# Residual rows and expert scatters written straight to the output

## The chip, the cores and the metric

The kernel runs on one core of one Trainium2 chip. The metric is the device time of one execution in microseconds; the kernel before took 1955.67 us, the median of three runs (1955.59 to 1955.83). The changed kernel computes the same block.

## The reference

One encoder block over 1040 tokens (16 learned meta tokens ahead of 1024 sequence tokens) with 1024 channels. A mixer (differential attention and pooling) comes first; then an expert-choice mixture of 16 experts: each expert picks the 130 tokens with the highest affinity to it, meta tokens among them where they win, and the meta rows are dropped at the end.

```python
def _expert_choice_ffn(h, w_router, w_gate, w_up, w_down):
    cap = EXPERT_CAPACITY_FACTOR * L // N_EXPERTS                 # 130
    aff = jax.nn.softmax(jnp.einsum('bld,de->ble', h, w_router), axis=-1)
    gates, idx = lax.top_k(jnp.swapaxes(aff, 1, 2), cap)
    xg = jax.vmap(lambda hb, ib: hb[ib])(h, idx)
    a = jax.nn.silu(jnp.einsum('becd,edf->becf', xg, w_gate)) * jnp.einsum('becd,edf->becf', xg, w_up)
    y = jnp.einsum('becf,efd->becd', a, w_down) * gates[..., None]
    return jax.vmap(lambda ib, yb: jnp.zeros((L, D)).at[ib.reshape(-1)].add(yb.reshape(-1, D)))(idx, y)

    h = h + jnp.einsum('blm,md->bld', mix, w_out[l])
    h = h + _expert_choice_ffn(_rms(h, ln2_g[l]), w_router[l], w_gate[l], w_up[l], w_down[l])
    return h[:, N_META:]
```

## The kernel before

The program is written engine by engine; every engine runs its own list in order, and semaphores hold it where it needs another's result. The stages are: input norm and projections (to about 290 us of the span), attention and pooling (to about 550), output projection with the second norm and the router (to 672), the routing (to 721) and the experts (from 737).

In the output projection stage nine tiles of up to 128 token rows pass. For each, VectorE writes the residual row `h2` (L1237), and SyncE stores it to the DRAM tensor `sums` (L506) and the normalised row to `table` (L508). In the routing VectorE holds the affinities as 32 rows of 528 (two halves of the tokens for 16 experts), and finds the 136 largest of each row in 17 rounds of eight: maxima (L1263), their places (L1264), and a replacement by -1 (L1266). TensorE turns the two sorted halves against each other, and VectorE merges them into the token numbers `idx` (128 + 2 rows per expert) and the gates `gat` (L1272 to L1277).

Then the experts. GpSimd gathers an expert's 130 rows from `table` by `idx` (L633 and L635); TensorE transposes them in three steps (L1622, L1623), ScalarE takes them as `x_hl` and `x_bf` (L958, L959), VectorE forms the low part (L1320). Weights come in chunks of 2 MB into four buffers, issued by SyncE (L454); each chunk is two units. For a unit, ScalarE cuts the high part (`cut_hi`, L925), VectorE the low part (`cut_lo`, L1284), TensorE multiplies (`products`, L1648 to L1657, 32 products), ScalarE and VectorE add the parts (L934, L1291). Four units may lie ready; a chunk is loaded once the four-back chunk is cut low. An expert has eight chunks for gate and up and four for down; the down part of expert e is computed after the gate and up parts of expert e + 1. A finished expert is turned back by TensorE (L1637), scaled by the gates on ScalarE (L968, L970) and added to `sums` by two indirect DMAs of GpSimd that add in memory (L644 for 128 rows, L646 for two); each pair waits for the pair before. After the last pair SyncE copies `sums` without its 16 meta rows to the output:

```python
            sp.wait_ge(s_scat, 16 * E)
            sp.wait_ge(s_scatx, 16 * E)
            sp.dma_start(out[0], sums[META:L, :]).then_inc(s_out, 16)
            sp.wait_ge(s_out, 16)
```

At the start of the experts VectorE's order is: `idx`, the cuts of units 0 to 3, the three low parts of x of expert 0, and then per unit one sum and one cut.

Of the kernel before, what the change touches and what calls it, by code (L numbers as in the profile page):

```python
# [26 lines left out]
U32 = mybir.dt.uint32  # L27
# [5 lines left out]
P = 128  # L33
# [11 lines left out]
E = 16  # L45
# [79 lines left out]
C_EDGE = 3 * P  # L125
C_COS = C_EDGE + GROUPS * 16
C_SIN = C_COS + L
# [4 lines left out]
def constants():  # L132

    c = np.zeros((P, C_END), np.float32)
    p = np.arange(P)
    c[p, C_ID + p] = 1.0
    c[p, C_REV + P - 1 - p] = 1.0
    c[:, C_BLK:C_BLK + P] = (p[:, None] // DH == p[None, :] // DH) / DH
    c[:, C_ONE:C_ONE + P] = 1.0 / DV
    t = np.arange(L)  # L140
    for g, w in enumerate(WINDOWS):
        count = np.minimum(t + w // 2, L) - np.maximum(t - w // 2, 0)
        edge = (w / count).astype(np.float32)
        c[:, C_EDGE + 16 * g:C_EDGE + 16 * g + 8] = edge[:8]
        c[:, C_EDGE + 16 * g + 8:C_EDGE + 16 * g + 16] = edge[-8:]
    half = DH // 2
    freq = np.float32(10000.0) ** (-np.arange(half, dtype=np.float32) / np.float32(half))
    ang = t.astype(np.float32)[None, :] * freq[p % half][:, None]
    c[:, C_COS:C_COS + L] = np.cos(ang)
    c[:, C_SIN:C_SIN + L] = np.sin(ang) * np.where(p % DH < half, -1.0, 1.0)[:, None]  # L150
    return c


def block_kernel(nc, x, meta_tokens, ln1_g, w_in, q_norm_g, k_norm_g, lambda_q1, lambda_k1,
# [8 lines left out]
    with ctx:  # L163
# [78 lines left out]
        lost = tmp_r[:, 2500:2500 + 2 * E].rearrange("p (r e) -> p r e", r=2)  # L242
        step = tmp_r[:, 2600:2600 + 2 * E].rearrange("p (r e) -> p r e", r=2)

        raw = [at(f"raw{i}", i * 4 * SLOT, [KD, 512]) for i in range(RAW)]
# [41 lines left out]
        dv_mean = cst[:, C_ONE:C_ONE + P]  # L287
        edge = cst[:, C_EDGE:C_COS].rearrange("p (g c) -> p g c", g=GROUPS)
        poolw = sb("poolw", [P, GROUPS, P])
# [15 lines left out]
        idx = sb("idx", [P, 2, E], I32)  # L305
        gat = sb("gat", [P, 2, E])

        PS = ctx.enter_context(nc.psum_tensor("PS", [P, 8, 512], F32))

        def two_banks(b, rows=P):  # L310
# [38 lines left out]
                             "ids_tr", "both_ready", "turned", "route_ready"))  # L349
        s_rev = sem("s_rev")  # L350
        s_w = [sem(f"s_w{i}") for i in range(RAW)]
        s_gath, s_gathx, xg_tr, x_ready, xl_ready = (
# [5 lines left out]
        a_mul, a_low, y_tr, y_taken = (sem(n) for n in ("a_mul", "a_low", "y_tr", "y_taken"))  # L358
        s_scat, s_scatx, s_out = (sem(n) for n in ("s_scat", "s_scatx", "s_out"))

# [29 lines left out]
        def _(sp):  # L390
# [109 lines left out]
            for t in range(NT):  # L500
# [4 lines left out]
                sp.wait_ge(h2_ready, t + 1)  # L505
                sp.dma_start(sums[P * t:P * t + R, :], h2[t % 2][0:R, :]).then_inc(s_sums[t % 2], 16)  # L506
                sp.wait_ge(hn_ready, t + 1)
# [14 lines left out]
            sp.wait_ge(s_scatx, 16 * E)  # L522
            sp.dma_start(out[0], sums[META:L, :]).then_inc(s_out, 16)
            sp.wait_ge(s_out, 16)

        @block.gpsimd
        def _(pool):
# [110 lines left out]
            def scatter(e):  # L638

                if e:  # L640
                    pool.wait_ge(s_scat, 16 * e)
                    pool.wait_ge(s_scatx, 16 * e)
                pool.wait_ge(y_taken, 2 * e + 2)
                pool.indirect_dma_start(sums, bass.IndirectOffsetOnAxis(ap=idx[:, 0, e:e + 1], axis=0), y_sb, None,  # L644
                                        compute_op=ALU.add).then_inc(s_scat, 16)
                pool.indirect_dma_start(sums, bass.IndirectOffsetOnAxis(ap=idx[0:CAPX, 1, e:e + 1], axis=0), yx_sb, None,  # L646
                                        compute_op=ALU.add).then_inc(s_scatx, 16)

# [49 lines left out]
        def _(act):  # L698
# [262 lines left out]
            def take_y(e, rest):  # L961

                act.wait_ge(y_tr, 2 * e + rest + 1)
                if not rest:
                    if e:
                        act.wait_ge(s_scat, 16 * e)
                        act.wait_ge(s_scatx, 16 * e)
# [58 lines left out]
        def _(dve):  # L1026
# [249 lines left out]
            link(dve.tensor_tensor(step, step, lost, ALU.mult))  # L1276
            dve.tensor_tensor(idx[:], step, both[:, :, 0, :], ALU.add).then_inc(route_ready, 1)  # L1277


            def cut_lo(n):  # L1280
# [46 lines left out]
            def gate_up(e):  # L1327
                for n in range(2 * GC):
# [3 lines left out]
                    else:  # L1332
                        sum_up(e, 2 * q + s - 2)
                    ahead(2 * gate_up_chunk(e) + n)
                    if e == 0 and n in (2, 3):
                        take_x(1, n - 2)
# [13 lines left out]

            for n in range(CUT):
                cut_lo(n)
            for b in range(3):
                take_x(0, b)
            for e in range(E + 1):
                if e < E:
# [5 lines left out]
        def _(pe):  # L1362
# [248 lines left out]
            def x_transposes(e, b):  # L1611

                if b == 0:
                    pe.wait_ge(s_gath, 16 * e + 16)
                    pe.wait_ge(s_gathx, 16 * e + 16)
                    if e >= 3:
                        pe.wait_ge(y_taken, 2 * e - 4)
                if b == 2:
                    pe.wait_ge(xl_ready, 3 * e + 1)
# [41 lines left out]
            def gate_up(e):  # L1661
                pe.wait_ge(xl_ready, 3 * e + 3)
                for n in range(2 * GC):
                    products(2 * gate_up_chunk(e) + n, gate_up_group(e) + n, *x_of(e), True, True)
                    if e == 0 and n in (1, 2):
                        x_transposes(1, n - 1)
# [51 lines left out]
```

## Time and profile before

| | |
|---|---|
| median of three runs | 1955.67 us |
| profiled execution | 1961.55 us |
| its span | 1959.7 us |
| TensorE busy | 1781.2 us (91%) |
| VectorE busy | 1537.5 us (78%) |
| ScalarE busy | 1315.1 us (67%) |
| GpSimd busy | 976.4 us (50%) |
| mean granted TensorE clock | 0.953 |

All times below are microseconds from the start of the span of the profiled execution. Busy shares are means over the whole span; the stages differ much, so the stretches are read apart. In the rows, PE is TensorE, DVE VectorE, ACT ScalarE, POOL GpSimd, SP SyncE and SPq its DMA queue; an arrow in brackets behind a row says how long the engine was idle before and what ended that. Reading back from the end, the chain that ended last lies on TensorE for 60% of the span, on GpSimd and VectorE for 11% each.

### The profile page before, as it was taken

The page shows a single profiled execution, that of the slowest core. Times are in us where ns is not written, and L with a number is a line of the kernel's source. Part 1 is how long each engine was busy: PE and PEld are TensorE (multiplying, and loading weights), DVE is VectorE, ACT ScalarE, POOL GpSimd, SP SyncE. Part 2 cuts the span into 40 slices and gives each one's busy share as a digit, 9 for nine tenths or more (in the row PEclk, how much of TensorE's full clock was granted, in tenths as well). Part 3 has the DMA queues.
Part 4 walks back from the last instruction along what each step waited for, and adds up shares of the span by engine and source line. Part 5 has one row for each costly group of instructions (what it writes and reads, how often), then busy time and mean ns, then how long its engine had stood idle before and what let it go on. Part 6 is the DMA issues. An engine that isn't in the chain of part 4 may idle for free.

```text
span 1959.7 us, 37961 instructions
## 1 busy us (share of the span) xinstructions
PE 1781.2 (91%) x15794; PEld 1616.7 (82%) x15794; DVE 1537.5 (78%) x1561; ACT 1315.1 (67%) x1736; POOL 976.4 (50%) x579
## 2 busy tenths in 40 slices
PE   4999778999779619999999999999999999999994
PEld 3798756677645319999999999999999999999994
DVE  5128996888775487888888888888889889889892
ACT  5126666777633307778878878878878878778772
POOL 1045560000002106959568568578578577587471
PEclk7999988999879859999999999999999999999997
DMA  6022265440126517999999999999999999999994
GB/s 198 1 65 68 85 146 147 93 93 22 45 98 215 177 61 267 334 347 328 366 348 356 355 349 368 345 348 367 346 347 369 355 338 368 353 340 367 344 337 117
DMA packets 243322, 488.64 MB, mean 249 GB/s; under 512 B 9312, under 2 KB 28512, under 8 KB 242960
## 3 DMA queue, kind: packets, MB, share of 16 engines
q1 hardware_dynamic: 234064, 456.40, 65.4%
q0 software_dynamic: 9088, 29.83, 7.0%
q8 instruction: 125, 2.05, 0.4%
q14 instruction: 45, 0.37, 0.1%
HBM read 456.38 MB, written 34.01 MB: 250 GB/s over the span
## 4 chain that ended last, share of the span: by engine, by line
PE 60%; POOL 11%; DVE 11%; issue 8%; ACT 7%; DMA 2%; SPq 0%; DVEq 0%; ACTq 0%; POOLq 0%
PE PS L1657 13%; PE PS L1648 13%; PE PS L1651 6%; PE PS L1654 6%; POOL a_bf L670 4%; POOL act_f L669 3%; PE PS L1573 3%; PE PS L1416 3%; PE PS L1401 3%; PE PS L1492 3%; POOL a_hl L677 3%; PE PS L1440 3%; ACT w_hi L925 2%; DVE tmp_r L1130 2%; PE PS L1472 2%
## 5 line engine op out<-in xcount | busy, mean ns | idle before, releaser
L1284 DVE TENSOR_TENSOR w_lo<-raw,w_hi 128x2048 bf16<-128x2048 f32 x384 | 927.8, 2418 | 138.8 <-ACT w_hi L925 131.6
L925 ACT ACTIVATE w_hi<-raw 128x2048 fp32r<-128x2048 f32 x384 | 733.2, 1910 | 35.8 <-PE PS L1657 34.4
L669 POOL TENSOR_TENSOR act_f<-silu,up_s 128x260 f32<-128x260 f32 x128 | 199.8, 1561 | 299.8 <-issue 286.5
L1657 PE MATMUL PS<-x_hl,w_hi 128*128 128x260 f32 x2048 | 309.0, 293 | 0.0
L677 POOL TENSOR_TENSOR a_hl<-act_f,a_hl 128x260 fp32r<-128x260 f32 x128 | 294.9, 2319 | 26.5 <-ACT a_hl L948 26.5
L1648 PE MATMUL PS<-x_hl,w_hi 128*128 128x260 f32 x2048 | 290.9, 284 | 2.7 <-DVE x_hl L1320 1.2
L1648 PEld LDWEIGHTS PS<-x_hl,w_hi 128*128 128x128 f32 x2048 | 263.7, 189 | 3.6 <-DVE w_lo L1284 1.8
L1657 PEld LDWEIGHTS PS<-x_hl,w_hi 128*128 128x128 f32 x2048 | 260.3, 189 | 0.0
L670 POOL TENSOR_TENSOR a_bf<-silu,up_s 128x260 bf16<-128x260 f32 x128 | 228.7, 1786 | 0.0
L934 ACT ACTIVATE low_sum<-PS 128x260 f32<-128x260 f32 x320 | 123.3, 385 | 124.6 <-PE PS L1657 124.3
L1651 PE MATMUL PS<-x_bf,w_lo 128*128 128x130 bf16 x2048 | 164.4, 222 | 0.0
L1654 PE MATMUL PS<-x_bf,w_lo 128*128 128x130 bf16 x2048 | 161.1, 220 | 0.0
L1657 PE MATMUL PS<-a_hl,w_hi 128*128 128x260 f32 x1024 | 154.6, 293 | 0.0
L1648 PE MATMUL PS<-a_hl,w_hi 128*128 128x260 f32 x1024 | 145.9, 285 | 0.0
L1648 PEld LDWEIGHTS PS<-a_hl,w_hi 128*128 128x128 f32 x1024 | 131.3, 189 | 0.0
L1657 PEld LDWEIGHTS PS<-a_hl,w_hi 128*128 128x128 f32 x1024 | 131.0, 190 | 0.0
L1651 PEld LDWEIGHTS PS<-x_bf,w_lo 128*128 128x128 bf16 x2048 | 119.3, 98 | 12.9
L1654 PEld LDWEIGHTS PS<-x_bf,w_lo 128*128 128x128 bf16 x2048 | 129.8, 98 | 0.0
L653 POOL TENSOR_TENSOR out_r<-out_r,hp_r 128x1024 f32<-128x1024 f32 (+1 forms) x9 | 21.4, 2374 | 214.1 <-DMA hp_r<-sums 214.1
L1416 PE MATMUL PS<-hT_hi,w_in_hi 128*128 128x346 f32 (+1 forms) x288 | 98.9, 343 | 2.9 <-issue 2.9
L806 ACT ACTIVATE aT_hi<-PS 128x384 fp32r<-128x384 f32 (+1 forms) x108 | 49.5, 458 | 75.8 <-PE PS L1455 74.6
L1440 PE MATMUL PS<-stk 128*128 128x348 f32 (+1 forms) x432 | 89.7, 360 | 8.5 <-DMA stk<-parts 4.7
(180 smaller groups left out, 3074.9 us busy)
## 6 DMA issues: line engine op xcount, KB each, us to landing
raw<-in_w_gate SPq DMA_DIRECT2D x64, 2048.0 KB, 11.3
raw<-in_w_up SPq DMA_DIRECT2D x64, 2048.0 KB, 9.7
raw<-in_w_down SPq DMA_DIRECT2D x64, 2048.0 KB, 9.0
stk<-parts POOLq DMA_DIRECT2D x24, 520.0 KB, 9.7
w_raw<-in_w_in SPq DMA_DIRECT2D x12, 512.0 KB, 4.6
parts<-stage SPq DMA_DIRECT2D x16, 346.0 KB, 2.9
w_out_r<-in_w_out SPq DMA_DIRECT2D x2, 2048.0 KB, 20.5
sums<-out_half SPq DMA_DIRECT2D x16, 256.0 KB, 2.0
```

The costliest lines, as they stand in the source:

```text
L669: pool.tensor_tensor(act_f[u][:], gate[:], up_s[u][:], ALU.mult).then_inc(a_mul, 1)
L670: pool.tensor_tensor(a_bf[e % 2][:, fs, :], gate[:], up_s[u][:], ALU.mult).then_inc(a_mul, 1)
L677: pool.tensor_tensor(a_hl[e % 2][:, fs, CAP:2 * CAP], act_f[u][:], a_hl[e % 2][:, fs, 0:CAP].bitcast(F32), ALU.subtract).then_inc(a_low, 1)
L925: act.activation(w_hi[n % CUT][:], raw[g % RAW][:, :, 256 * u:256 * u + 256], ACT.Copy).then_inc(hi_ready, 1)
L934: act.activation(low_sum[g % 2][:], PS[:, b:b + 2, CAP:2 * CAP], ACT.Copy).then_inc(part_ready, 1)
L1284: dve.tensor_tensor(w_lo[n % CUT][:], raw[g % RAW][:, :, 256 * u:256 * u + 256], w_hi[n % CUT][:].bitcast(F32), ALU.subtract).then_inc(lo_ ...
L1416: ins = pe.matmul(PS[:, i % 4, 0:WID[c]], w, h, start=k == 0 and n == 0, stop=k == KD - 1 and n == 2)
L1440: ins = pe.matmul(PS[0:R, 3 * m + c, 0:CHW], stk[b][:, m, n, P * q:P * q + R], stk[b][:, m, 2, CHS * c:CHS * c + CHW], start=n == 0, stop= ...
L1648: pe.matmul(PS[:, b, 0:2 * CAP], hi[:, k, one], of_hl[:, k, :], start=begins and k == 0, stop=False, skip_group_check=True)
L1651: pe.matmul(PS[:, b, 0:CAP], lo[:, k, one], of_bf[:, k, :], start=False, stop=ends and k == KD - 1, skip_group_check=True)
L1654: pe.matmul(PS[:, b + 1, 0:CAP], lo[:, k, two], of_bf[:, k, :], start=begins and k == 0, stop=False, skip_group_check=True)
L1657: ins = pe.matmul(PS[:, b + 1, 0:2 * CAP], hi[:, k, two], of_hl[:, k, :], start=False, stop=ends and k == KD - 1, skip_group_check=True)
```

## The change

Residual rows are stored to the output tensor itself, without the meta rows, and the experts' results are added there. `sums` stays for the first half of the output projection. A meta token has no row in the output, so an expert that chose one gets, in its place, a token that it did not choose, with the gate set to zero. For that VectorE runs two further rounds of the search (the 16 next best of each row, `find_left`); a product on TensorE behind the first weight unit spreads their numbers over all rows (`left_diag` against a constant of 1/128), and VectorE picks by meta number and builds `row` (`find_rows`). `kept` is 1 for a token that is no meta token. `idx` still serves the gathers; `row` serves the scatters.

```diff
@@ SyncE, output projection
-                sp.dma_start(sums[P * t:P * t + R, :], h2[t % 2][0:R, :]).then_inc(s_sums[t % 2], 16)
+                skip = META if t == 0 else 0
+                sp.dma_start(out[0, P * t + skip - META:P * t + R - META, :], h2[t % 2][skip:R, :]
+                             ).then_inc(s_sums[t % 2], 16)
@@ SyncE, end
             sp.wait_ge(s_scatx, 16 * E)
-            sp.dma_start(out[0], sums[META:L, :]).then_inc(s_out, 16)
-            sp.wait_ge(s_out, 16)
@@ GpSimd, scatter
                 pool.wait_ge(y_taken, 2 * e + 2)
-                pool.indirect_dma_start(sums, bass.IndirectOffsetOnAxis(ap=idx[:, 0, e:e + 1], axis=0), y_sb, None,
+                pool.wait_ge(row_ready, 2)
+                pool.indirect_dma_start(out[0], bass.IndirectOffsetOnAxis(ap=row[:, 0, e:e + 1], axis=0), y_sb, None,
                                         compute_op=ALU.add).then_inc(s_scat, 16)
...
@@ ScalarE, take_y
                 if not rest:
+                    act.wait_ge(row_ready, 2)
@@ VectorE, routing
-            dve.tensor_tensor(idx[:], step, both[:, :, 0, :], ALU.add).then_inc(route_ready, 1)
+            link(dve.tensor_tensor(step, step, both[:, :, 0, :], ALU.add))
+            dve.tensor_copy(idx[:], step).then_inc(route_ready, 1)
+            def find_left():
+                for r in range(2):
+                    best = left[:, 8 * r:8 * r + 8]
+                    link(dve.match_replace(affT, left[:, 0:8] if r else mv[:, 8 * (ROUNDS - 1):8 * ROUNDS], affT, -1.0))
+                    link(dve.max(best, affT))
+                    link(dve.max_index(left_id[:, 8 * r:8 * r + 8], best, affT))
+                link(dve.tensor_copy(left_f, left_id))
+                dve.tensor_tensor(left_diag, ident[0:2 * E, E:2 * E].unsqueeze(2).broadcast_to([2 * E, E, META]),
+                                  left_f.unsqueeze(1).broadcast_to([2 * E, E, META]), ALU.mult).then_inc(left_ready, 1)
+                link(dve.tensor_scalar(kept[:], step, float(META), None, ALU.is_ge))
+                link(dve.tensor_scalar(other[:], step, -float(HALF_A), None, ALU.add))
+                count(dve.tensor_tensor(other[:], other[:], kept[:], ALU.mult))
+                link(dve.tensor_tensor(same[:], step.unsqueeze(3).broadcast_to([P, 2, E, META]),
+                                       cst[:, C_NUM:C_COS].unsqueeze(1).unsqueeze(1).broadcast_to([P, 2, E, META]),
+                                       ALU.is_equal))
+            def find_rows():
+                dve.wait_ge(left_turned, 1)
+                far = PS[:, 7, 0:E * META].rearrange("p (e t) -> p e t", e=E)
+                for r in range(2):
+                    at = count(dve.scalar_tensor_tensor(out=same[:, r, :, :], in0=far, scalar=float(P),
+                                                        in1=same[:, r, :, :], op0=ALU.mult, op1=ALU.mult))
+                dve.wait_ge(dve_chain, at)
+                link(dve.tensor_reduce(step, same[:], AX.X, ALU.add))
+                dve.scalar_tensor_tensor(out=row[:], in0=step, scalar=float(HALF_A - META), in1=other[:],
+                                         op0=ALU.add, op1=ALU.add).then_inc(row_ready, 1)
+                dve.tensor_tensor(gat[:], gat[:], kept[:], ALU.mult).then_inc(row_ready, 1)
+            find_left()
@@ VectorE, experts
                     ahead(2 * gate_up_chunk(e) + n)
+                    if e == 0 and n == 0:
+                        find_rows()
...
-            for n in range(CUT):
-                cut_lo(n)
+            cut_lo(0)
+            cut_lo(1)
             for b in range(3):
                 take_x(0, b)
+            cut_lo(2)
+            cut_lo(3)
@@ TensorE
+                if b == 1 and e == 1:
+                    pe.wait_ge(row_ready, 1)
...
                     products(2 * gate_up_chunk(e) + n, gate_up_group(e) + n, *x_of(e), True, True)
+                    if e == 0 and n == 0:
+                        pe.wait_ge(left_ready, 1)
+                        pe.matmul(PS[:, 7, 0:E * META], dv_mean[0:2 * E, :], left_diag.rearrange("p e t -> p (e t)"), start=True, stop=True
+                                  ).then_inc(left_turned, 1)
```

VectorE's list between the routing and the first sum of expert 0, before. `w_lo` rows are the cuts of units 0 to 3, `x_hl` rows the low parts of x, `gate_s` the first sum:

```order
L1277 TENSOR_TENSOR idx<-tmp_r 128x32
L1284 TENSOR_TENSOR w_lo_106<-raw_98,w_hi_102 128x2048
L1284 TENSOR_TENSOR w_lo_107<-raw_98,w_hi_103 128x2048
L1284 TENSOR_TENSOR w_lo_108<-raw_99,w_hi_104 128x2048
L1284 TENSOR_TENSOR w_lo_109<-raw_99,w_hi_105 128x2048
L1320 TENSOR_TENSOR x_hl<-PS,x_hl 128x3x130 x2
L1320 TENSOR_TENSOR x_hl<-PS,x_hl 128x2x130
L1291 TENSOR_TENSOR gate_s_118<-PS,low_sum_116 128x260
```

The same place of VectorE now, from the end of the second added search round (`MAX_INDEX`) on; ahead of it stand `idx` and the rest of the two rounds:

```order
L1298 MAX_INDEX tmp_r<-tmp_r,trig_r 32x8
L1299 CAST tmp_r<-tmp_r 32x16
L1300 TENSOR_TENSOR tmp_r<-cst,tmp_r 32x256
L1302 TENSOR_SCALAR kept<-tmp_r 128x32
L1303 TENSOR_SCALAR other<-tmp_r 128x32
L1304 TENSOR_TENSOR other<-other,kept 128x32
L1305 TENSOR_TENSOR same<-tmp_r,cst 128x512
L1328 TENSOR_TENSOR w_lo_107<-raw_99,w_hi_103 128x2048
L1328 TENSOR_TENSOR w_lo_108<-raw_99,w_hi_104 128x2048
L1364 TENSOR_TENSOR x_hl<-PS,x_hl 128x3x130 x2
L1364 TENSOR_TENSOR x_hl<-PS,x_hl 128x2x130
L1328 TENSOR_TENSOR w_lo_109<-raw_100,w_hi_105 128x2048
```

The cuts of units 2 and 3 stand behind x instead of ahead of it, and the added search and five small operations ahead of the first cut.

TensorE's list around the end of the first weight unit of expert 0, before (`products` of units 0 and 1):

```order
L1654 MATMUL PS<-x_bf,w_lo_106 128x130 x8
L1657 MATMUL PS<-x_hl,w_hi_102 128x260 x8
L1648 MATMUL PS<-x_hl,w_hi_103 128x260 x8
L1651 MATMUL PS<-x_bf,w_lo_107 128x130 x8
L1654 MATMUL PS<-x_bf,w_lo_107 128x130 x8
```

And now, with the names of weight buffers counted one higher:

```order
L1704 MATMUL PS<-x_bf,w_lo_107 128x130 x8
L1707 MATMUL PS<-x_hl,w_hi_103 128x260 x8
L1717 MATMUL PS<-tmp_r,cst 128x256
L1698 MATMUL PS<-x_hl,w_hi_104 128x260 x8
L1701 MATMUL PS<-x_bf,w_lo_108 128x130 x8
```

One product of 256 columns has come in between the two units; nothing else on TensorE has moved.

## Rows read from the trace of the kernel before

**Rows 1.** Busy time by stretches: stretch, length, engines, granted clock, DMA share, GB/s.

```profile
core 0 of [0], span 1959.7 us
...
840.00:860.00 20.00, 17.71 (x178) 17.21 (x176) 15.56 (x11) 12.96 (x14) 17.91 (x10) 0.91 0.90 327
...
1300.00:1600.00 300.00, 299.81 (x3254) 293.34 (x3251) 264.61 (x193) 242.72 (x276) 211.71 (x114) 1.00 0.99 352
```

**Rows 2.** Time order of the tail: start, duration, engine, line, operation.

```profile
1917.26 1.98 POOL L644 DMA_INDIRECT sums<-y,idx  x1 [14.37 <-ACT yx L970]
...
1934.10 1.11 ACT L968 ACTIVATE y<-PS,gat 128x1024 f32<-128x1024 f32 x1 [1.78 <-PE PS L1637]
...
1938.23 1.57 POOL L644 DMA_INDIRECT sums<-y,idx  x1 [17.33 <-ACT yx L970]
1940.10 1.36 POOL L646 DMA_INDIRECT sums<-yx,idx  x1 [0.30 <-issue]
1944.68 0.59 SPq L523 DMA_DIRECT2D out<-sums  x1
```

**Rows 3.** DMA issues of the last 25 us; last column microseconds from issue to landing.

```profile
sums<-y,idx POOLq DMA_INDIRECT x1, 6.2
sums<-yx,idx POOLq DMA_INDIRECT x1, 4.5
out<-sums SPq DMA_DIRECT2D x1, 14.7
```

**Rows 4.** Time order of VectorE at the end of the routing and after.

```profile
712.47 0.70 DVE L1263 MAX8 tmp_r<-trig_r 32x8 f32<-32x528 f32 x1
...
714.80 0.70 DVE L1263 MAX8 tmp_r<-trig_r 32x8 f32<-32x528 f32 x1
...
721.33 0.19 DVE L1277 TENSOR_TENSOR idx<-tmp_r 128x32 int32<-128x32 f32 x1
721.44 8.89 DVE L1284 TENSOR_TENSOR w_lo<-raw,w_hi 128x2048 bf16<-128x2048 f32 x4
733.69 0.56 DVE L1320 TENSOR_TENSOR x_hl<-PS,x_hl 128x390 fp32r<-128x390 f32 x1 [3.36 <-ACT x_bf L959]
...
744.31 2.29 DVE L1284 TENSOR_TENSOR w_lo<-raw,w_hi 128x2048 bf16<-128x2048 f32 x1 [1.37 <-ACT w_hi L925]
746.52 0.42 DVE L1291 TENSOR_TENSOR gate_s<-PS,low_sum 128x260 f32<-128x260 f32 x1
```

**Rows 5.** Time order of GpSimd: the first gathers.

```profile
722.36 2.32 POOL L633 DMA_INDIRECT xg<-table,idx  x1 [49.70 <-DVE idx L1277]
724.98 1.73 POOL L635 DMA_INDIRECT xgx<-table,idx  x1 [0.30 <-issue]
735.82 0.97 POOL L633 DMA_INDIRECT xg<-table,idx  x1 [9.11 <-PE PS L1623]
```

**Rows 6.** DMA issues from 715 to 735 us.

```profile
raw<-in_w_up SPq DMA_DIRECT2D x1, 2048.0 KB, 10.3
...
xgx<-table,idx POOLq DMA_INDIRECT x1, 5.9
```

**Rows 7.** Time order of TensorE at the start of expert 0.

```profile
731.00 0.45 PE L1622 MATMUL PS<-cst,xg 128*128 128x128 f32 x1 [10.36 <-DMA xgx<-table,idx]
...
736.75 2.10 PE L1648 MATMUL PS<-x_hl,w_hi 128*128 128x260 f32 x8 [1.22 <-DVE x_hl L1320]
...
748.63 0.27 PE L1622 MATMUL PS<-cst,xg 128*128 128x128 f32 x1
...
749.45 1.19 PE L1648 MATMUL PS<-x_hl,w_hi 128*128 128x260 f32 x8
```

**Rows 8.** TensorE's groups by line and shape, 560 to 740 us.

```profile
L1502 PE MATMUL PS<-o_sq,cst 128*128 128x272 f32 x8 | 2.9, 445 | 0.0
```

**Rows 9.** Time order of SyncE's queue and of ScalarE.

```profile
730.36 0.37 SPq L454 DMA_DIRECT2D raw<-in_w_up  x1
...
762.62 1.93 ACT L925 ACTIVATE w_hi<-raw 128x2048 fp32r<-128x2048 f32 x1
```

More of the change, by code:

```diff
@@ L125 @@
 C_EDGE = 3 * P
-C_COS = C_EDGE + GROUPS * 16
+C_NUM = C_EDGE + GROUPS * 16
+C_COS = C_NUM + META
 C_SIN = C_COS + L
@@ L137, in constants @@
     c[p, C_REV + P - 1 - p] = 1.0
+    c[:, C_NUM:C_COS] = np.arange(META)
     c[:, C_BLK:C_BLK + P] = (p[:, None] // DH == p[None, :] // DH) / DH
@@ L243, in block_kernel @@
         step = tmp_r[:, 2600:2600 + 2 * E].rearrange("p (r e) -> p r e", r=2)
+        left, left_id = (tmp_r[0:2 * E, at:at + META] for at in (2640, 2660))
+        left_id = left_id.bitcast(U32)
+        left_f = tmp_r[0:2 * E, 2680:2680 + META]
+        left_diag = tmp_r[0:2 * E, 2700:2700 + E * META].rearrange("p (e t) -> p e t", e=E)
+        same = at("same", 200000, [2, E, META])
         raw = [at(f"raw{i}", i * 4 * SLOT, [KD, 512]) for i in range(RAW)]
@@ L287, in block_kernel @@
         dv_mean = cst[:, C_ONE:C_ONE + P]
-        edge = cst[:, C_EDGE:C_COS].rearrange("p (g c) -> p g c", g=GROUPS)
+        edge = cst[:, C_EDGE:C_NUM].rearrange("p (g c) -> p g c", g=GROUPS)
         poolw = sb("poolw", [P, GROUPS, P])
@@ L306, in block_kernel @@
         gat = sb("gat", [P, 2, E])
+        row = sb("row", [P, 2, E], I32)
+        kept, other = sb("kept", [P, 2, E]), sb("other", [P, 2, E])
         PS = ctx.enter_context(nc.psum_tensor("PS", [P, 8, 512], F32))
@@ L350, in block_kernel @@
         s_rev = sem("s_rev")
+        left_ready, left_turned, row_ready = (sem(n) for n in ("left_ready", "left_turned", "row_ready"))
         s_w = [sem(f"s_w{i}") for i in range(RAW)]
@@ L358, in block_kernel @@
         a_mul, a_low, y_tr, y_taken = (sem(n) for n in ("a_mul", "a_low", "y_tr", "y_taken"))
-        s_scat, s_scatx, s_out = (sem(n) for n in ("s_scat", "s_scatx", "s_out"))
+        s_scat, s_scatx = sem("s_scat"), sem("s_scatx")
         STEPS = HEADS * NT
@@ L643, in scatter @@
                 pool.wait_ge(y_taken, 2 * e + 2)
-                pool.indirect_dma_start(sums, bass.IndirectOffsetOnAxis(ap=idx[:, 0, e:e + 1], axis=0), y_sb, None,
+                pool.wait_ge(row_ready, 2)
+                pool.indirect_dma_start(out[0], bass.IndirectOffsetOnAxis(ap=row[:, 0, e:e + 1], axis=0), y_sb, None,
                                         compute_op=ALU.add).then_inc(s_scat, 16)
-                pool.indirect_dma_start(sums, bass.IndirectOffsetOnAxis(ap=idx[0:CAPX, 1, e:e + 1], axis=0), yx_sb, None,
-                                        compute_op=ALU.add).then_inc(s_scatx, 16)
+                pool.indirect_dma_start(out[0], bass.IndirectOffsetOnAxis(ap=row[0:CAPX, 1, e:e + 1], axis=0), yx_sb,
+                                        None, compute_op=ALU.add).then_inc(s_scatx, 16)
             for t in range(NT):
```

## The prediction

> **What bounds the kernel now.** I read the busy time by stretches first, then the time order of the last 45 us, then that of the stretch in which the routing ends and the first expert begins. In the steady part of the expert stage TensorE works 299.81 of 300 us at a granted clock of 1.00, with VectorE at 264.61 and the DMA engines at 0.99 [rows 1]: whatever adds work to TensorE there lengthens the kernel by it, and VectorE has some 12% to spare. So two places decide about the change: the tail, where TensorE is done and only transfers follow, and the hand-over from the routing to the first expert, where all engines wait for one chain.
>
> In the tail GpSimd issues the two scatters of expert 15 at 1938.23 and 1940.10 [rows 2]; they land 6.2 and 4.5 us later, the second at 1944.6 [rows 3], and at 1944.68 SyncE issues the copy of `sums` to the output, 4 MB, which lands after 14.7 us, at 1959.4 [rows 2, 3]. The span ends at 1959.7 [rows 1]. No engine works beside the copy.
>
> At the hand-over VectorE writes `idx` (721.33) [rows 4], GpSimd issues the gathers of expert 0 (722.36 and 724.98) [rows 5], the second lands 5.9 us after its issue [rows 6], TensorE transposes from 731.00 [rows 7], VectorE takes the first third of x from 733.69 [rows 4], and the first product starts at 736.75 [rows 7]. VectorE cuts four weight units (8.89 us) while the gather is under way and then idles for 3.36 us, until ScalarE has x [rows 4].
>
> **The change, part by part.** *The copy out.* It goes, and the two waits for the scatters, which SyncE and GpSimd both have already, become the end. What is left behind them is what lay behind the copy, 1959.7 - (1944.68 + 14.7) = 0.3 us. So the tail gives 1959.7 - 1944.68 - 0.3 = 14.7 us [rows 1 to 3]. Nothing hides the copy, and what is late next are the scatters themselves, which stay, with 130 rows per expert as before.
> The row has 14.7 us for 4.2 MB, read and written. The Trainium skill, SBUF — State Buffer, "The DMA setup-cost knee", puts a transfer at about 2 us plus its bytes at 436 GB/s; an estimate by that page is 2 + 9.6 = 11.6 us, by which the tail would give 11.6 and the kernel would come out 3.1 us later than I say. The row decides.
>
> *The residual rows.* Nine stores go to the output instead of `sums`, at the same place on SyncE's queue and with the same counts, the first 16 rows shorter. Cost 0.
>
> *The scatters.* The same 128 + 2 rows, to other addresses. Meta tokens that an expert chose become rows that are otherwise not touched, so the traffic is the same. A wait for `row_ready` stands ahead of each scatter and of ScalarE's `y`; it is fulfilled some 1190 us before the last. A fulfilled wait has no row; it costs between 0 and the 0.30 us that GpSimd idles between two issues [rows 2], at the one place on the path, and I take 0.
>
> *VectorE, up to `idx`.* The sum is written to `step` and copied to `idx`: one 128x32 operation more. Its 0.19 and a hop of 0.04 to whatever waits: +0.23 us on the chain [rows 4].
>
> *VectorE, `find_left`.* Two more rounds of the search (replace, maxima, their places). A round of the 17 before takes 714.80 - 712.47 = 2.33 us [rows 4], so 4.7. A cast at 0.2, a 32x256 product at about the 0.42 of a 128x260 one, three 128x32 operations at 0.19 and hops, and one of 128x512, which the 0.56 of 128x390 [rows 4] scaled by elements makes 0.7. Sum 6.5 us, from 721.7 to 728.2. Then cuts 0 and 1, at 8.89 / 4 = 2.2 each [rows 4]: VectorE is free at 732.7. In the old order it became free at 730.3, and x was wanted at 733.69: the added search lies in the old idle 3.36 us and in the place of the cuts 2 and 3 that moved behind x. Cover left: 1.0 us. Without it, each us more delays the first product by one.
>
> *The gather.* GpSimd's issue took 2.32 and 1.73 us beside the cuts and 0.97 for the next expert's, when VectorE had only a short operation [rows 5]. If that difference comes from the cuts, then beside the search the issues take about 1.0 and 0.9, the second gather is issued at 722.36 + 0.23 + 1.0 + 0.3 = 723.9 and done issuing at 724.8 instead of 726.7, and it lands at about 729 instead of 730.9 [rows 6]. TensorE then transposes up to 2 us sooner and VectorE's 732.7 is what ends last: x begins at 732.7 instead of 733.69, -1.0. If the issues stay as long as they were, x begins at 733.9, +0.23. The nearest row for a GpSimd issue with no cut beside it is the 0.97, so I take -1.0, and keep +0.23 as the other end, or +0.8 if the operations without a row of their own (1.8 of the 6.5 us) take twice as long.
> The issue beside the cuts is the longer one in these rows. The Trainium skill, SBUF — State Buffer, "Who interferes with whom", has VectorE's two-input `tensor_tensor` contend with GpSimd's reads, and infers that making descriptors, which needs the write side, is not held up by it. By that inference the issues stay at 2.32 and 1.73 and the first term is +0.23, not -1.0: the sum comes out 1.2 us later, which no verdict here turns on.
>
> *The loads.* SyncE's load of chunk 4 waits for cut 1 and that of chunk 5 for cut 3. Chunk 4 goes from about 726 to 732.7, chunk 5 from 730.36 [rows 9] to about 740.2, behind the moved cuts. Such a load took 10.3 us to land [rows 6], so it is there at 750.5, and its first reader, ScalarE's cut 10, comes at 762.62 [rows 9]. Cost 0, cover 12 us. The product that wants cut 2 comes two products after the first, and the cut is done 2.3 us after x. Cost 0.
>
> *TensorE.* One 32-row product of 256 columns behind the first weight unit, in a queue with no gaps: it counts in full. The 128x272 product with the same constant took 0.445 us [rows 8]; I take 0.45. Bounds are 0.2 and 0.85, the latter at the lower of the two clock levels (1.2 GHz), which holds till about there: eight like products took 2.10 us in the first unit and 1.19 in the fourth [rows 7].
>
> *VectorE, `find_rows`.* Behind cut 4: two 128x256 operations at 0.42, a 128x512 reduction at 0.7 and two of 0.19, about 1.9 us with overlap. In the old times, cut 4 ends at 744.31 + 2.29 = 746.6, so the bank is read and the rows written by 748.2, and the transposes into that bank come at 748.63 + 0.45. Queued behind is the sum of unit 1, which ends at 746.94 + 1.9 = 748.8; the fourth unit, which needs its bank, comes at 749.45 + 0.45 [rows 4, 7]. ScalarE's second silu and cut 5 wait for that sum too and come some 0.7 us late, on engines with spare time. So 0, with 0.9 and 1.1 us of cover; bounds 0 and +1.9.
>
> Sum: -14.7 - 1.0 + 0.45 = -15.2 us. The profiled execution took 1961.55 us around a span of 1959.7, so it would take 1946.3. The median of the runs shown is 1955.67, 5.9 us (0.3%) less than the profiled one; I apply the same difference: **1940.5 us**. A difference of 0.2%, 3.9 us, is about what a measurement of this kernel can tell from none.
>
> **The rivals.**
> *The hand-over eats part of it.* Search or `find_rows` is late, the first product starts 0.8 us later than before instead of 1.0 sooner, and TensorE then also waits for `find_rows` (1.9): 1940.5 + 1.8 + 1.9 = 1944.2, and 1948.3 if a hole like the one of the next rival (4.1) opens as well. For it: VectorE has only 1.0 us of cover before x and 0.9 before the bank. Against: the two lie 13 us apart with idle time of VectorE between.
> *The early hole closes.* Between 840 and 860 us TensorE is idle for 20 - 17.71 = 2.3 us and its granted clock is 0.91, which is 1.8 us more [rows 1]: 4.1 us that hang on how the other engines happen to stand to each other. If the shift closes it, 1936.4; against it, they all follow TensorE and would be shifted as a whole.
> *Slower: the scatters into the output are slow.* No row shows a scatter to that tensor. The last pair takes 1944.68 - 1938.23 = 6.45 us; the pair before has from 1917.26 to 1934.10 = 16.84 us until ScalarE must write `y` again [rows 2]. At a pair time t the end moves by (t - 6.45), and by (t - 16.84) once that is positive; the gain of 15.2 is lost when 2t - 23.3 > 15.2, from t = 19.3, three times as long. At four times (25.8) the end moves by 28.3 and the time is 1968.8. Against it: the copy put 4.2 MB into the same tensor in 14.7 us.
> *Nothing gained.* The program's end waits for something the copy hid. Then 1956. Against it: the last engine's work before the copy starts at 1940.10 [rows 2].
>
> **How the numbers follow.** Forecast 0.80, with 1938 to 1943.5 of its own; part eaten 0.10; hole closed 0.05; slower 0.02; nothing 0.03. The range takes in the forecast, the closed hole at 1936.4 and the eaten case without its second hole: 1936 to 1945.5. Faster by over 0.2% (below 1951.8) are the first three, 0.95; within it, 0.03; slower 0.02.
>
> **What would show it.** The changed profile should have no transfer after the last scatter and a span end within 0.5 us of its landing; GpSimd's first gather at about 1.0 us and the first x taken by VectorE with no idle time before it; two cuts behind x; the product of 256 columns once, at 0.4 to 0.9 us; no wait of TensorE in the first 30 us of the experts. A first product later than 15.5 us after `idx` would refute the gather step; a span that ends more than 1 us after the last scatter lands would refute the main term.

## The result, and the profile after

The changed kernel takes 1948.15 us (median of 11 runs, 1944.16 to 1954.51), the kernel before 1955.83 beside it (11 runs, 1952.87 to 1962.7). The ratio is 0.9956, with an interval of 0.9944 to 0.9968: 8.6 us faster, between 6.3 and 11.0. The prediction was 1940.5 in a range of 1936 to 1945.5. The direction is right, the gain is a little over half of the 15.2 that was worked out, and the time lies outside the range.

First the tail of the profile after, in time order (start, duration, engine, line, operation, idle time before it and what ended it):

```profile
core 0 of [0], span 1946.3 us
...
1930.24 1.10 ACT L982 ACTIVATE yx<-PS,gat 2x1024 f32<-2x1024 f32 x1 [1.13 <-PE PS L1687]
1932.21 1.57 POOL L655 DMA_INDIRECT out<-y,row  x1 [17.41 <-ACT yx L982]
1934.08 1.36 POOL L657 DMA_INDIRECT out<-yx,row  x1 [0.30 <-issue]
```

and the DMA issues of its last 16 us (last column: microseconds from issue to landing):

```profile
out<-y,row POOLq DMA_INDIRECT x1, 6.1
out<-yx,row POOLq DMA_INDIRECT x1, 4.4
```

These answer to [rows 2, 3]. The scatters are issued in the same 1.57 and 1.36 us and land as fast as into `sums`; the copy is gone. The second lands at 1934.08 + 4.4 = 1938.5, and by the prediction the span should end 0.3 us later. It ends at 1946.3, 7.8 us later, and in the time order nothing stands in that stretch.

What stands there is an instruction that the time order leaves out, as it leaves out drains, branches and semaphore instructions. A view by source line shows it; the line is that of the block which holds the engines' programs, and the instructions are those at its end. The columns are durations in ns (least, median, most), and the starts of the first and the last. In the kernel after:

```profile
L165 SPq DRAIN  x1: 7/7/7, 1938.7 to 1938.7; - x1
L165 POOLq DRAIN  x1: 7257/7257/7257, 1938.8 to 1938.8; - x1
L165 POOLq EVENT_SEMAPHORE  x2: 17/17/17, 1946.1 to 1946.2; - x2
```

and in the kernel before, where the line has another number:

```profile
L163 POOLq DRAIN  x1: 7255/7255/7255, 1944.9 to 1944.9; - x1
L163 SPq COMPARE_BRANCH  x1: 33/33/33, 1959.3 to 1959.3; - x1
```

When its last wait is over, GpSimd drains, for 7.26 us in both kernels, and the program ends only behind that. Before, the drain ran from 1944.9 to 1952.1, wholly beside the copy, which SyncE awaited until 1959.3. After, SyncE is done at 1938.7 and everything waits for GpSimd until 1946.1.

In the profile after, the same view has a drain at this place for every engine: 7 ns on SyncE, 443 ns on VectorE, 1.07 us on TensorE and 1.13 us on ScalarE, all over by 1938.7. Only GpSimd's is long. Why it takes 7.26 us no run here shows.

Then the hand-over to the first expert, in the profile after, VectorE first:

```profile
714.99 0.18 DVE L1290 CAST idx<-tmp_r 128x32 int32<-128x32 f32 x1
715.08 0.07 DVE L1296 MATCH_VALUE_LOAD trig_r<-tmp_r,trig_r 32x8 f32 x1
...
720.79 0.68 DVE L1305 TENSOR_TENSOR same<-tmp_r,cst 128x512 f32<-128x512 f32 x1
721.51 4.49 DVE L1328 TENSOR_TENSOR w_lo<-raw,w_hi 128x2048 bf16<-128x2048 f32 x2
725.92 1.03 DVE L1364 TENSOR_TENSOR x_hl<-PS,x_hl 128x390 fp32r<-128x390 f32 x2
```

GpSimd:

```profile
716.01 1.09 POOL L643 DMA_INDIRECT xg<-table,idx  x1 [49.53 <-DVE idx L1290]
717.40 0.91 POOL L645 DMA_INDIRECT xgx<-table,idx  x1 [0.30 <-issue]
```

SyncE's load of chunk 4, before and after:

```profile
725.95 0.37 SPq L454 DMA_DIRECT2D raw<-in_w_gate  x1
```

```profile
726.03 0.37 SPq L464 DMA_DIRECT2D raw<-in_w_gate  x1
```

TensorE:

```profile
720.87 0.45 PE L1672 MATMUL PS<-cst,xg 128*128 128x128 f32 x1 [6.79 <-DMA xgx<-table,idx]
...
726.54 0.48 PE L1672 MATMUL PS<-cst,xg 128*128 128x128 f32 x1 [2.33 <-DVE x_hl L1364]
...
728.98 2.10 PE L1698 MATMUL PS<-x_hl,w_hi 128*128 128x260 f32 x8 [1.22 <-DVE x_hl L1364]
...
732.60 1.27 PE L1707 MATMUL PS<-x_hl,w_hi 128*128 128x260 f32 x8
733.80 0.69 PE L1717 MATMUL PS<-tmp_r,cst 32*128 32x256 f32 x2
734.42 1.23 PE L1698 MATMUL PS<-x_hl,w_hi 128*128 128x260 f32 x8
```

`find_left` runs from 715.08 to 721.47, 6.4 us. The issues take 1.09 and 0.91 us instead of 2.32 and 1.73 [rows 5]. Before, chunk 4's load was issued while the gathers were under way; now it comes 5.2 us after the transposes have begun. From `idx` the transposes begin after 5.88 us, instead of 9.67 [rows 4, 7]. VectorE takes x directly behind its two cuts, without idle time, and TensorE waits 2.33 us for it. From `idx` to the first product it is 13.99 us instead of 15.42. The last row but one is the new product of 256 columns, in two instructions that take 0.69 us together.

Last the early hole and the steady part, which answer to [rows 1] (stretch, length, busy time of TensorE, its weight loads, VectorE, ScalarE and GpSimd, granted clock, DMA share, GB/s):

```profile
840.00:860.00 20.00, 17.68 (x162) 17.19 (x161) 14.00 (x11) 14.40 (x17) 10.06 (x8) 0.83 0.87 317
1300.00:1600.00 300.00, 299.83 (x3258) 293.48 (x3256) 264.31 (x190) 242.19 (x276) 209.50 (x114) 1.00 0.99 353
```

The steady part is unchanged. The hole is still there, at a clock of 0.83 instead of 0.91.

One warning on these two profiles. Their spans differ by 13.4 us, more than the ratio says, because `idx` is written at 721.33 in the one and at 714.99 in the other. That isn't the change's: over the twelve profiled executions of this study, `idx` comes anywhere from 712.56 to 722.71, both in variants of the kernel after, and at 712.57 in a variant of the one before. The granted clock ahead of it differs too. The first 60 us, before and after:

```profile
0.00:60.00 60.00, 33.28 (x136) 26.66 (x137) 28.55 (x49) 26.27 (x44) 5.66 (x15) 0.77 0.49 162
```

```profile
0.00:60.00 60.00, 33.94 (x139) 27.09 (x140) 28.54 (x49) 26.37 (x44) 5.46 (x15) 1.00 0.49 162
```

That is not all of it, as `idx` comes at 722.71 in an execution that shows 1.00 there; what makes up the rest stays open. So from here on stretches are measured from `idx`: to the transposes, to the first product, from the last landing to the end, and all the way to the end.

### The profile page after: what moved, and what is told of

The parts are those of the page before. It is cut to its first block, busy times and chain, and to the rows that moved or that the text cites. A ratio compares the mean times of both kernels' runs of the same rounds, so it can differ in the third digit from the quotient of the medians.

```text
span 1946.3 us, 38019 instructions
## 1 busy us (share of the span) xinstructions
PE 1776.2 (91%) x15796; PEld 1613.0 (83%) x15796; DVE 1543.2 (79%) x1583; ACT 1314.6 (68%) x1736; POOL 976.3 (50%) x579
## 4 chain that ended last, share of the span: by engine, by line
PE 63%; DVE 11%; POOL 10%; issue 8%; ACT 6%; DMA 2%; SPq 0%; DVEq 0%; ACTq 0%; POOLq 0%
PE PS L1707 14%; PE PS L1698 14%; PE PS L1701 7%; PE PS L1704 7%; POOL a_bf L681 4%; POOL act_f L680 3%; PE PS L1621 3%; PE PS L1464 3%; PE PS L1449 3%; PE PS L1540 3%; POOL a_hl L688 2%; PE PS L1488 2%; DVE tmp_r L1142 2%; PE PS L1520 2%; ACT w_hi L936 2%
## 5 line engine op out<-in xcount | busy, mean ns | idle before, releaser
L680 POOL TENSOR_TENSOR act_f<-silu,up_s 128x260 f32<-128x260 f32 x128 | 204.2, 1596 | 299.0 <-issue 287.4
L688 POOL TENSOR_TENSOR a_hl<-act_f,a_hl 128x260 fp32r<-128x260 f32 x128 | 287.0, 2257 | 26.4 <-ACT a_hl L959 26.4
L1488 PE MATMUL PS<-stk 128*128 128x348 f32 (+1 forms) x432 | 85.6, 348 | 9.1 <-DMA stk<-parts 4.7
```

The costliest lines, as they stand in the source:

```text
L680: pool.tensor_tensor(act_f[u][:], gate[:], up_s[u][:], ALU.mult).then_inc(a_mul, 1)
L688: pool.tensor_tensor(a_hl[e % 2][:, fs, CAP:2 * CAP], act_f[u][:], a_hl[e % 2][:, fs, 0:CAP].bitcast(F32), ALU.subtract).then_inc(a_low, 1)
L1488: ins = pe.matmul(PS[0:R, 3 * m + c, 0:CHW], stk[b][:, m, n, P * q:P * q + R], stk[b][:, m, 2, CHS * c:CHS * c + CHW], start=n == 0, stop= ...
```

## The experiments

The theory on the tail: GpSimd's drain has a fixed length, lay under the copy before, and is the end now. Its rivals: another piece of closing work is what takes the 7 us; or the drain is long because it waits until the scatters have wholly arrived in the output. On the hand-over, the disputed question is what made the gather land sooner, and what x waits for now.

### The drain left out after the change (a_nodrain)

```diff
-        block = ctx.enter_context(nc.Block())
+        block = ctx.enter_context(nc.Block(no_gpsimd_drain=True))
```

> The changed kernel without GpSimd's drain at the end of the program. Theory (the drain of 7.26 us that the copy used to cover is what the span now ends with): from the landing of the last scatter to the end 0.5 us instead of 7.75, the time 7.3 us under the changed kernel's 1948.2, so 1941, ratio to before 0.992. Rival (the end waits until the added rows are settled in memory, and GpSimd's drain only lasts as long): the end stays 7.7 us behind the landing, 1948, ratio 0.996.

Measured: 1939.0 us (7 runs, 1938.19 to 1947.99) against 1956.79; the ratio is 0.9912, 0.9893 to 0.993, so 17.2 us are gained, 13.7 to 20.9. The end of GpSimd's work and SyncE's last instruction, in time order and by source line:

```profile
1941.26 1.36 POOL L657 DMA_INDIRECT out<-yx,row  x1 [0.30 <-issue]
```

```profile
core 0 of [0], span 1946.2 us
...
L165 SPq DRAIN  x1: 7/7/7, 1945.9 to 1945.9; - x1
```

SyncE and GpSimd still wait for the scatters; the span ends 0.52 us behind the landing instead of 7.73. This is what the prediction thought the change would do, and the 15.2 us that it worked out lie within this interval. In this execution the clock between 840 and 860 us is 0.91 again:

```profile
840.00:860.00 20.00, 17.67 (x171) 17.23 (x169) 16.62 (x12) 12.95 (x16) 18.70 (x11) 0.91 0.90 330
```

### GpSimd's waits ahead of the drain left out (a_nowait)

```diff
-            pool.wait_ge(s_scat, 16 * E)
-            pool.wait_ge(s_scatx, 16 * E)
```

> The changed kernel without GpSimd's two waits for the last scatters; SyncE still waits for both. Theory (a drain of fixed length that begins when GpSimd has nothing left): the drain begins some 0.2 us behind the last issue, about 3.1 us before the landing, lasts 7.26, and the end comes 4.5 us behind the landing: 3.2 us under the changed kernel, 1945. Rival 1 (settling in memory): end 7.7 us behind the landing, 1948. Rival 2 (the drain holds until the queued scatters have landed and then takes its 7 us): a drain of 10 us, 1948.

Measured: 1946.95 us (7 runs); the ratio is 0.9954, 0.9935 to 0.9972, not to be told from the change's own. Its end:

```profile
1937.91 1.36 POOL L657 DMA_INDIRECT out<-yx,row  x1 [0.30 <-issue]
```

```profile
core 0 of [0], span 1946.8 us
...
L165 POOLq DRAIN  x1: 10183/10183/10183, 1936.4 to 1936.4; - x1
...
L165 SPq DRAIN  x1: 7/7/7, 1942.6 to 1942.6; - x1
```

Here the drain stands in the queue while GpSimd still works on the issues, which end at 1937.91 + 1.36 = 1939.27. It ends at 1936.35 + 10.18 = 1946.53, that is 7.26 us after the issues, though the second scatter lands only at 1942.3, in the middle of it. So here the 7.26 us count from the end of the last issue, and they don't wait for the rows to arrive: the second rival falls. The expectation gave that rival a drain of 10 us, and 10.18 are recorded, but by that rival the last 7 us would begin at the landing, and the end would come at about 1949.6. By the trace the end comes 4.43 us behind the landing, 3.3 us sooner than with the waits; the ratios are too wide to show that.

### The copy alone taken away, and the drain alone (b_nocopy, b_nodrain)

Both are the kernel before, with one edit each:

```diff
-            sp.dma_start(out[0], sums[META:L, :]).then_inc(s_out, 16)
-            sp.wait_ge(s_out, 16)
```

> The kernel before without the copy of sums to the output (the output is left unwritten); nothing else is changed, so it is the tail's term alone. Theory: the end moves from 15.1 us behind the last scatter's landing to 7.75, a gain of 7.4 us, 1948.4, ratio 0.996. The prediction's own term: gain 14.7, 1941.1, ratio 0.9925.

```diff
-        block = ctx.enter_context(nc.Block())
+        block = ctx.enter_context(nc.Block(no_gpsimd_drain=True))
```

> The kernel before without GpSimd's drain. Theory: the drain (1944.87 to 1952.1) lies under the copy (to 1959.4), so 0, ratio 1.000. Rival (what lies behind the landing is not the drain but slow for other reasons that this option takes away too): below 0.998.

Measured: without the copy, which leaves the output unwritten, 1948.57 us (11 runs), ratio 0.9954, 0.9939 to 0.9969: as much as the whole change gives. Without the drain alone 1960.08 (10 runs), ratio 1.0015, 0.9998 to 1.0032: nothing gained. The block's end in the first, then the copy and SyncE's end in the second:

```profile
core 0 of [0], span 1952.1 us
...
L163 SPq DRAIN  x1: 7/7/7, 1944.6 to 1944.6; - x1
...
L163 POOLq DRAIN  x1: 7255/7255/7255, 1944.6 to 1944.6; - x1
```

```profile
out<-sums SPq DMA_DIRECT2D x1, 15.3
```

```profile
L163 SPq DRAIN  x1: 7/7/7, 1958.7 to 1958.7; - x1
```

With the runs above this makes four cases (the corner without both is a_nodrain, the kernel after), in microseconds from the landing of the last scatter to the end of the span, out of the traces:

| | with the drain | without |
|---|---|---|
| with the copy | 15.11 (before) | 15.86 |
| without the copy | 7.72 (7.73 after) | 0.52 |

The closing time is that of the longer of the two, the copy (14.7 us before, 15.3 where the drain is left out) or the drain (7.26), and about half a microsecond. Taking away the drain alone is worth nothing, the copy alone 7.4 us, and both 14.6. The first rival falls with this table, as the corner without both leaves no room for other closing work. That the residual rows and the scatters go to another tensor is no part of the 7.4, as the kernel without the copy still has them in `sums`.

### What made the gather land sooner (a_cutsfirst, b_order, b_lateload, a_cutslate)

The kernel after, with the two cuts put back ahead of the search:

```diff
-            find_left()
...
             cut_lo(0)
             cut_lo(1)
+            find_left()
             for b in range(3):
                 take_x(0, b)
```

> The changed kernel with VectorE's cuts 0 and 1 ahead of the added search instead of behind it; the same work in all before x. Theory (the cuts slow GpSimd's issue of the gathers, and chunk 4's load, which follows cut 1, slows the landing): the two issues take 2.3 and 1.7 us again instead of 1.09 and 0.91, the first transposes come about 9.5 us behind idx instead of 5.9, the first product 15.2 instead of 14.0. Rival (the issues were shorter for another reason, such as what lay on GpSimd before): issues 1.1 and 0.9, transposes at 5.9, product at 14.0.

The kernel before, with only the order of the cuts changed:

```diff
-            for n in range(CUT):
-                cut_lo(n)
+            cut_lo(0)
+            cut_lo(1)
             for b in range(3):
                 take_x(0, b)
+            cut_lo(2)
+            cut_lo(3)
```

> The kernel before with cuts 2 and 3 moved behind x, nothing else. Theory: the gathers are still issued beside cuts 0 and 1 (2.3 and 1.7 us) and land as before, VectorE is only idle longer: first product 15.4 us behind idx as before, and the later load of chunk 5 costs nothing. Rival (the move of the cuts is what brought x earlier): 14.2.

The kernel before, with the load of chunk 4, which waits for cut 1, held until the first third of expert 0's x is transposed:

```diff
                         slot_free(gate_up_chunk(e) + c)
+                        if e == 0 and c == RAW:
+                            sp.wait_ge(xg_tr, 1)
                         load_gate_up(e, c)
```

> The kernel before with SyncE's load of chunk 4 held until TensorE has transposed the first third of x of expert 0, so that nothing else is loaded while the gather lands. Theory (half of the gather's gain is the landing beside that load): the issues stay at 2.3 and 1.7 us, the second gather lands about 2.5 us behind the end of its issue instead of 4.3, the first transposes come 7.9 us behind idx instead of 8.8 to 10.5. Rival (the landing does not depend on the load): 8.8 to 10.5.

And the first of these kernels with that same wait, cuts first and load held:

```diff
                         slot_free(gate_up_chunk(e) + c)
+                        if e == 0 and c == RAW:
+                            sp.wait_ge(xg_tr, 1)
                         load_gate_up(e, c)
...
-            find_left()
...
             cut_lo(0)
             cut_lo(1)
+            find_left()
```

> The changed kernel with cuts 0 and 1 ahead of the added search, as in the earlier run, and with the load of chunk 4 held until the first third of x is transposed. Theory: issues 2.3 and 1.7, first transposes 7.9 us behind idx instead of 9.2 there and 5.9 in the changed kernel. Rival: 9.2.

Each of the four was executed once, so their traces count here and not their times (1954.93, 1952.22, 1959.04 and 1945.37 us). The issues with the cuts first, in time order, and the first transpose:

```profile
722.39 2.31 POOL L643 DMA_INDIRECT xg<-table,idx  x1 [49.88 <-DVE idx L1290]
725.01 1.73 POOL L645 DMA_INDIRECT xgx<-table,idx  x1 [0.30 <-issue]
```

```profile
730.53 0.45 PE L1671 MATMUL PS<-cst,xg 128*128 128x128 f32 x1 [10.07 <-DMA xgx<-table,idx]
```

The same in the kernel before with the load held, and the load:

```profile
722.15 2.32 POOL L635 DMA_INDIRECT xg<-table,idx  x1 [49.69 <-DVE idx L1279]
724.78 1.73 POOL L637 DMA_INDIRECT xgx<-table,idx  x1 [0.30 <-issue]
```

```profile
728.11 0.45 PE L1624 MATMUL PS<-cst,xg 128*128 128x128 f32 x1 [7.67 <-DMA xgx<-table,idx]
```

```profile
729.92 0.37 SPq L454 DMA_DIRECT2D raw<-in_w_gate  x1
```

The issues are as long in both, and yet the transposes come 2.2 us sooner from `idx` (9.16 against 6.99). All of it in one table, in microseconds from the write of `idx`:

| beside the issues | chunk 4's load | transposes begin | first product |
|---|---|---|---|
| cuts | runs beside the gather (before, b_nocopy, b_nodrain, b_order, a_cutsfirst) | 8.8 to 10.5 | 14.5 to 16.3 |
| cuts | held (b_lateload, a_cutslate) | 7.0, 6.8 | 12.7, 14.0 |
| search | comes later by itself (after, a_nodrain, a_nowait, a_onecut, a_best) | 5.7 to 5.9 | 11.8 to 14.0 |

Held, the two runs differ by 0.2 us; beside the load, the five differ by 1.7. So with the search ahead of the cuts two things happen. The issue is shorter, which brings the transposes about 1.0 us; and the load of chunk 4, whose wait for cut 1 ends later, no longer runs beside the gather. Between kernels that differ in the held load alone, that brings 2.3 us (a_cutsfirst to a_cutslate) and 2.6 to 3.5 (the three kernels with the old order to b_lateload). The transposes came at 6.82 and 6.99 us, sooner than the 7.9 expected of both. Step by step from before to after, 9.67, 9.16 (a_cutsfirst), 6.82 (a_cutslate) and 5.88 make 0.5, 2.3 and 0.9 us, each step from single executions.

The 0.5 is not resolved. The two runs of the first row with cuts 2 and 3 behind x are its lowest, 8.77 in b_order and 9.16 in a_cutsfirst, against 9.62 to 10.50 for the other three; and b_order's first product, at 14.52, is nearer to its rival's 14.2 than to the 15.4 expected. Whether the gather is slowed by these cuts, or by chunk 5's load that follows cut 3, or whether single executions differ by as much, stays open.

### What x waits for now (a_onecut)

```diff
             cut_lo(0)
-            cut_lo(1)
             take_x(...)
+            cut_lo(1)
```

> The changed kernel with one cut instead of two between the search and x. Theory (with the gather early, VectorE is what x waits for): x of the first third is taken 8.7 us behind idx instead of 10.9, the first product comes at 11.8 instead of 14.0, and the second unit does not wait for its cut. Rival (x waits for ScalarE and the gather): product at 14.0.

One execution (1950.03 us). VectorE, and the first product:

```profile
726.04 2.29 DVE L1328 TENSOR_TENSOR w_lo<-raw,w_hi 128x2048 bf16<-128x2048 f32 x1
728.25 0.56 DVE L1364 TENSOR_TENSOR x_hl<-PS,x_hl 128x390 fp32r<-128x390 f32 x1
```

```profile
731.31 2.10 PE L1698 MATMUL PS<-x_hl,w_hi 128*128 128x260 f32 x8 [1.22 <-DVE x_hl L1364]
```

With `idx` at 719.51, x comes after 8.74 us instead of 10.93 and the product after 11.80 instead of 13.99, one cut less. After the change it is VectorE's own queue that x waits for, as the prediction had it, and of the 3.8 us by which the transposes come sooner after `idx`, only 1.4 reach the first product. The rival falls: x comes sooner with one cut less.

### What beats both kernels (a_best)

No drain, one cut ahead of x, and the 128-row scatter issued as soon as `y` is written, with only the 2-row one waiting for `yx`:

```diff
-        block = ctx.enter_context(nc.Block())
+        block = ctx.enter_context(nc.Block(no_gpsimd_drain=True))
...
-                pool.wait_ge(y_taken, 2 * e + 2)
                 pool.wait_ge(row_ready, 2)
+                pool.wait_ge(y_taken, 2 * e + 1)
...
+                pool.wait_ge(y_taken, 2 * e + 2)
...
             cut_lo(0)
-            cut_lo(1)
             for b in range(3):
                 take_x(0, b)
+            cut_lo(1)
```

> The changed kernel without GpSimd's drain, with one cut ahead of x, and with the scatter of 128 rows issued when its own rows are ready instead of those of both scatters. Theory: from idx to the end 1223.5 us (as without the drain) less 2.2 at x and about 2 at the last scatter, 1219.3; time 1935, ratio to before 0.989. Rival (the expert stage gives back what the start gains): 1223, ratio 0.991.

Measured: 1937.07 us (4 runs, 1933.16 to 1938.86) against 1960.1; the ratio is 0.9886, 0.9869 to 0.9902, so 22.3 us are gained, 19 to 26. From `idx` to the end it is 1218.8 us (1219.3 expected), against 1238.4 before, 1231.3 after and 1223.5 without the drain.

```profile
1924.49 1.57 POOL L655 DMA_INDIRECT out<-y,row  x1 [16.99 <-ACT y L981]
1927.07 1.36 POOL L658 DMA_INDIRECT out<-yx,row  x1 [1.00 <-ACT yx L983]
```

The first scatter now waits for `y`, and only the second for `yx`, which comes 1.00 us after GpSimd is free.

## Why the prediction was right or wrong

**The copy out: this step failed.** It said that the two waits for the scatters become the end, and that what is left behind them is what lay behind the copy, 0.3 us. The copy's own 14.7 us are right: it took 14.7 to 15.3 us wherever it ran. What was wrong is "Nothing hides the copy, and what is late next are the scatters themselves": late next is GpSimd's drain, which had ended under the copy, and 7.73 us are left behind the scatters. The term is −7.4, not −14.7. With the measured sizes of the other terms the sum is −7.4 − 1.2 + 0.8 = −7.8 us, which the ratio (−6.3 to −11.0) holds.

The rival "nothing gained: the program's end waits for something the copy hid" named the mechanism, and was set aside because the last engine's work before the copy starts at 1940.10 [rows 2]. That row shows the last counted work. The drain stood in the trace of before, in the instructions of the block's end, with its length and its start; reading it would have halved the term. The prediction's own test, a span that ends more than 1 us behind the last landing, is what refuted it.

The estimate by the Trainium skill, SBUF — State Buffer, "The DMA setup-cost knee", had the copy at 11.6 us. No run agrees: the copy took 14.7 to 15.3 us from issue to landing, and in the runs without the drain the end comes 15.86 us after the landing of the last scatter with the copy and 0.52 without.

**The residual rows, the scatters, the waits for `row_ready`:** 0, as said. The last pair lands in 6.1 and 4.4 us against 6.2 and 4.5 [rows 3]. Set side by side from the end of the first unit, the variants of the kernel after begin 0.8 us behind the kernel before (1.0 in a_cutslate), which is the product's, further down. Over the rest of the 384 units they fall back by at most 0.2 us more and come nearer by up to 0.5, but for the profiled execution of the change, which falls back by 1.48 us at once in the early hole (0.83 there). Six of the seven come 0.28 us nearer at one unit at about 1220 us; what does that no run shows.

**The chain up to `idx`:** +0.22 us from the first of the search's operations to `idx` (43.78 before, 44.0 after), predicted +0.23.

**`find_left` and the order of the cuts:** predicted 6.5 us, measured 6.4. The first x came 10.93 us after `idx`, directly behind two cuts, predicted 11.1, and the first product 13.99 us, 1.4 sooner than before; counted from ahead of the added operation that is −1.2, predicted −1.0. The numbers held, the reason only in part. The prediction put the sooner gather down to the shorter issue; most of it is the load of chunk 4 that no longer runs beside it. Its working moved that load from 726 to 732.7 and costed it at nothing, without asking what the load had cost the gather. That the size came out is in part luck. Before, x came 2.69 us behind the first transposes (733.69 − 731.00) [rows 4, 7], so that transposes 1.4 us sooner are enough to leave x to VectorE. The shorter issue brought only about 1.0; the moved load brought the rest.

The Trainium skill, SBUF — State Buffer, "Who interferes with whom", infers that descriptor making isn't held up by VectorE's two-input operations, by which the issues would have stayed at 2.32 and 1.73. Here they took 1.09 and 0.91 beside the search, and 2.31 and 1.73 again when the cuts came first, so for these issues the measurement speaks against that inference. An indirect issue also reads `idx`; whether this reading or the making of descriptors is what takes longer, no run separates.

**The loads behind it:** 0, as said; chunk 5's load is issued at 733.35, and the distance of the units to those before, shown under the scatters, doesn't change where it is used.

**The product of 256 columns:** this term was mis-sized, predicted 0.45 with a bound of 0.85. From the unit behind it on, counted from the end of the first unit, all variants are 0.81 to 0.86 us later than the kernel before (1.04 in a_cutslate). The 0.445 us of [rows 8] are the mean of one instruction, and such a product is two instructions, which overlap a little (0.72 us from the first's start to the second's end, not 0.89). The eight instructions of that row are four products with 2.9 us of busy time, 0.73 us each; scaled from 272 to 256 columns that is the 0.69 us which the new product took. One of the four, and from the kernel before the eight products that now stand behind the new one:

```profile
596.78 0.72 PE L1502 MATMUL PS<-o_sq,cst 128*128 128x272 f32 x2
```

```profile
741.89 1.12 PE L1648 MATMUL PS<-x_hl,w_hi 128*128 128x260 f32 x8
```

Those eight took 1.12 us and take 1.23 behind the new product, which is most of the rest. The bound of 0.85 was for the lower level of the clock. In the profile after, the first eight products of the unit take 2.10 us and the last eight, just ahead of the new one, 1.27, so the level had risen by then: that the bound comes close is chance. In a_cutslate the product itself took 0.91 us, which goes with its 1.04.

**`find_rows`:** 1.8 us, predicted 1.9, and 0 on TensorE, as said. So the rival "the hand-over eats part of it" fell too: its 1948.3 lies near the measured 1948.15, but the first product came sooner instead of later and TensorE did not wait for `find_rows`.

**The early hole** stayed, with one execution at 0.83 instead of 0.91, so that rival fell; so did the slower scatters, with the rows above.

## What to carry to other kernels

Before a last transfer is taken off the end, look at every engine's instructions behind its last wait, by the source line of the block's end: the time order of work leaves them out, and what a copy hides there is late next. A load that is moved changes what it runs beside as well as when it lands, so ask of its old place which small transfer it held up. The mean of a row is that of one instruction; before it is used as the price of one operation, count how many instructions the operation is. And when two profiles differ by more than their ratio, set them side by side from an event at the change's own place before crediting the change.

## What the runs showed of the hardware that was not expected

- GpSimd's drain at the end takes 7.26 us from its start in every run that has one with nothing in front of it, behind a landed scatter. Queued behind the last issue, in a_nowait, it ended 7.26 us after that issue, though a scatter landed within that time. At the program's start, ahead of its first transfer, a drain on GpSimd took 0.187 us.
- A gather of 130 rows beside a load of 2 MB brought the transposes 8.8 to 10.5 us after its indices were written, and 6.8 to 7.0 us with the load held. Between kernels that differ in this alone, the load cost 2.3 to 3.5 us.
- The indirect issue takes 2.31 and 1.73 us beside VectorE's two-input cuts, and 1.09 and 0.91 beside its search. Of the 2.04 us that this saves, only about 1.0 reached the transposes.
